# Attention with the values stationary and the turned probabilities moving, in the second block's first layer

**Profile.** One profiled execution on the slowest core, in us unless ns is written; L12 is line 12 of the kernel. 1 busy time (PEld: TensorE's weight loads), 2 busy tenths in 40 slices (PEclk: granted clock), 3 DMA queues, 4 the chain that ended last, 5 costly groups with the idle time before them and its releaser, 6 DMA issues. The chain is left out here.

```text
span 1133.9 us, 17977 instructions
## 1 busy us (share of the span) xinstructions
PE 1097.7 (97%) x7052; PEld 948.2 (84%) x7052; DVE 750.8 (66%) x1456; ACT 550.6 (49%) x986; POOL 44.5 (4%) x55
## 2 busy tenths in 40 slices
PE   8999999999999999999999999999999999999996
PEld 6877879899887877889999988898876887989865
DVE  4765756655555566776888888789777653834475
ACT  5543845444444543855444444435457623623273
POOL 1000001000000000000000000100300000000000
PEclk9999999999999999999999999999999999999999
DMA  9668055555554568045556546343335037864000
GB/s 340 236 207 307 2 154 181 177 194 187 186 180 160 186 193 321 2 149 188 167 192 206 188 161 200 102 149 112 110 140 187 2 112 261 196 171 138 30 18 39
DMA packets 52536, 182.30 MB, mean 161 GB/s; under 512 B 18661, under 2 KB 31333, under 8 KB 32869
## 3 DMA queue, kind: packets, MB, share of 16 engines
q1 hardware_dynamic: 52452, 181.16, 48.5%
HBM read 178.26 MB, written 2.89 MB: 160 GB/s over the span
## 5 line engine op out<-in xcount | busy, mean ns | idle before, releaser
L224 DVE TENSOR_TENSOR w_lo<-ring,w_hi 128x1024 fp32r<-128x1024 f32 x260 | 317.1, 1224 | 214.1 <-ACT w_hi L218 211.5
L218 ACT CAST w_hi<-ring 128x1024 fp32r<-128x1024 f32 x260 | 271.5, 1052 | 323.1 <-PE banks L280 319.1
L280 PE MATMUL banks<-shared_hi,w_hi 128*128 128x256 f32 (+1 forms) x448 | 134.0, 299 | 0.0
L280 PE MATMUL banks<-shared_lo,w_hi 128*128 128x256 f32 (+1 forms) x448 | 133.7, 298 | 0.0
L280 PE MATMUL banks<-shared_hi,w_lo 128*128 128x256 f32 (+1 forms) x448 | 133.6, 298 | 0.0
L280 PE MATMUL banks<-w_hi,u_hi 128*128 128x512 f32 x256 | 100.6, 393 | 0.0
L280 PE MATMUL banks<-w_lo,u_hi 128*128 128x512 f32 x256 | 100.4, 392 | 0.0
L280 PE MATMUL banks<-w_hi,u_lo 128*128 128x512 f32 x256 | 100.3, 392 | 0.0
L280 PEld LDWEIGHTS banks<-shared_hi,w_lo 128*128 128x128 f32 x448 | 85.7, 191 | 2.6
L280 PEld LDWEIGHTS banks<-shared_hi,w_hi 128*128 128x128 f32 x448 | 85.7, 191 | 2.5
L280 PEld LDWEIGHTS banks<-shared_lo,w_hi 128*128 128x128 f32 x448 | 85.7, 191 | 2.4
(11 more groups left out here) (401 smaller groups left out, 2257.0 us busy)
## 6 DMA issues: line engine op xcount, KB each, us to landing
ring<-in_w_up SPq DMA_DIRECT2D x32, 1024.0 KB, 5.1
ring<-in_w_down SPq DMA_DIRECT2D x32, 1024.0 KB, 5.1
ring<-in_w_in SPq DMA_DIRECT2D x24, 1024.0 KB, 6.4
ring<-in_ab_ada SPq DMA_DIRECT2D x12, 1024.0 KB, 5.2
ring<-in_cd_ada SPq DMA_DIRECT2D x12, 1024.0 KB, 5.1
ring<-in_cd_in SPq DMA_DIRECT2D x12, 1024.0 KB, 8.9
ring<-in_w_out SPq DMA_DIRECT2D x8, 1024.0 KB, 6.9
ring<-in_ab_in SPq DMA_DIRECT2D x16, 512.0 KB, 4.8
```

Of the source, the lines that this page charges most:

```text
L218: nc.scalar.copy(w_hi[:, n % PARTS, :], part_source(key, q)).then_inc(hi_ready, 1)
L224: nc.vector.tensor_tensor(w_lo[:, n % PARTS, :], part_source(key, q), w_hi[:, n % PARTS, :].bitcast(F32), ALU.subtract).then_inc(part_read ...
L280: mm = nc.tensor.matmul(dst, a, b, start=first_one and i == 0, stop=last_one and i == 2, skip_group_check=shares_bank)
```

**Timings so far.**

- time of the profiled execution: 1135.69 us
- its span: 1133.9 us
- granted TensorE clock, mean: 0.995
- TensorE busy: 1097.7 us (97%)
- VectorE busy: 750.8 us (66%)
- ScalarE busy: 550.6 us (49%)
- conversion of one part of the weights (L218, ScalarE): 260 times, mean 1052 ns
- subtraction for its low part (L224, VectorE): 260 times, mean 1224 ns

**Task.**

```python
def layer_ab(x, xc, c, c_ctx, w_ada, ...):
    ...                                    # conditions, norms, projection u = h @ w_in; uc for the context
    y_b = blocked_attn(q, concatenate([ck, k], axis=1), concatenate([cv, v], axis=1))   # 256 rows, 512 keys
    y_a = conformer_conv(u[..., :A_WIDTH], u[..., A_WIDTH:AB_Q_OFF], conv_w, conv_b, ln_g, ln_b)
    y = concatenate([y_a, y_b], axis=-1) * silu(z)
    x = x + gate * (y @ w_out)
    ...                                    # the same for the context's 256 rows, whose attention sees 256 keys

def dense_attn(q, k, v):                   # what blocked_attn does for each block of 128 rows
    s = einsum('bqkgd,bskd->bkgqs', qg, k) * dh ** -0.5
    p = softmax(s, axis=-1)
    return einsum('bkgqs,bskd->bqkgd', p, v)
```

**Patch.**

`attend` is replaced, in this layer, by `attend_by_feature`. The probabilities are turned by a plain product with a diagonal matrix of the inverse sums (`spread` writes it on VectorE) instead of a transpose, so the turned probabilities come out scaled. The values (128x64) are the stationary operand and the turned probabilities move, 128 columns at a time; two heads write to the lower and the upper 64 partitions of one bank. The products run eight units behind the scores. The result is already features by rows, so `out_project` leaves out its 16 transposes and gates straight from the banks; the first half of the heads is gated within the attention. The first two parts of the output weights are split at the end of the attention's stage instead of at the start of `out_project`. The units are ordered by key and value head.

```diff
-        next_key = {"ab_out": "cd_in", "cd_in": "cd_out", ("ffn", DEPTH - 1): "ab_in"}
+        next_key = {"attended": "ab_out", "ab_out": "cd_in", "cd_in": "cd_out", ("ffn", DEPTH - 1): "ab_in"}
...
-                    if attended is not None:
-                        for g in range(4):
-                            for t in range(4):
-                                mm = nc.tensor.transpose(banks[:, 4 + g, t * P:(t + 1) * P],
-                                                         mixed[:, t, BANK + g * P:BANK + (g + 1) * P], ident[:])
-                            mm.then_inc(turned_here, 1)
-                    else:
+                    if attended is None:
...
                         if attended is not None and q == 0:
-                            gate(0)
+                            gate(1)
+                            gate(3)
                         split_own(split_lo, dve, key, q)
...
+        def attend_by_feature(units, probs, probsT, diagonals, finals, gate_chunk, aside, aside_scalar, next_key):
...
+            SCALE, TURN, VALUES = 2, 3, 8
...
+                    def turn(i):
+                        pe.wait_ge(probs_ready, i + 1)
+                        pe.wait_ge(diagonal_ready, i + 1)
+                        if i >= 2:
+                            pe.wait_ge(turned_copied, i - 1)
+                        for r, (_, _, c0, n, _, _) in enumerate(units[i]["rows"]):
+                            for c in range(c0, c0 + n, P):
+                                mm = nc.tensor.matmul(banks[:, T + i % 2, c:c + P], probs[i % HELD][:, c:c + P],
+                                                      diagonals[i % DIAGONALS][:, r, :], start=True, stop=True)
+                        mm.then_inc(probs_turned, 1)
+
+                    def values(i):
+
+                        pe.wait_ge(turned_copied, i + 3)
+                        if i >= HALF_UNITS:
+                            pe.wait_ge(gate_done, i % 2 + 1)
+                        pair = (i, i + 2)
+                        for r in range(len(units[i]["rows"])):
+                            n_chunks = len(units[i]["rows"][r][4])
+                            for c in range(n_chunks):
+                                for u in pair:
+                                    _, _, c0, _, vs, out = units[u]["rows"][r]
+                                    mm = nc.tensor.matmul(out, vs[c], probsT[u % TURNED][:, c0 + c * P:c0 + (c + 1) * P],
+                                                          start=c == 0, stop=c == n_chunks - 1)
+                        mm.then_inc(values_ready, 1)
+
+                    scores(0)
+                    for i in range(n_units + VALUES + 2):
+                        if i % 2 == 1 and i + 1 < n_units:
+                            scores(i + 1)
+                            if i == 1:
+                                keep_busy(T + 1, 10)
+                        if i >= VALUES and i % 4 == 0 and i - VALUES < n_units:
+                            values(i - VALUES)
+                        if i >= VALUES and i % 4 == 2 and i - VALUES < n_units:
+                            values(i - VALUES - 1)
+                        if TURN <= i < n_units + TURN:
+                            turn(i - TURN)
+                    keep_busy(0, 4)
...
+                    def spread(w):
+
+                        if w >= DIAGONALS:
+                            dve.wait_ge(probs_turned, w - DIAGONALS + 1)
+                        for r in range(len(units[w]["rows"])):
+                            last = nc.vector.tensor_scalar(diagonals[w % DIAGONALS][:, r, :], ident[:],
+                                                           inverse[:, w % 3, r:r + 1], None, ALU.mult)
+                        last.then_inc(diagonal_ready, 1)
...
+                        if i == HALF_UNITS + 7:
+                            for j in range(2):
+                                dve.wait_ge(values_ready, HALF_UNITS // 2 - 1 + j)
+                                gate_chunk(j).then_inc(gate_done, 1)
+                    advance(more)
+                    for q in range(AHEAD):
+                        split_lo(dve, next_key, q)
...
+                    for i in range(n_units + TURN):
+                        if i < n_units:
+                            exponential(i)
+                        if i >= TURN:
+                            copy_turned(i - TURN)
+                        advance(more, 1)
+                    advance(more)
+                    for q in range(AHEAD):
+                        split_hi(act, next_key, q)
...
-                    for i in range(B_HEADS // 2):
-                        lanes = [slice(kv * HD, (kv + 1) * HD) for kv in range(B_KV)]
+                    for g in range(B_KV):
+                        pairs = [(i, kv) for i in (2 * g, 2 * g + 1) for kv in range(B_KV)]
...
+                                l, to = slice(kv * HD, (kv + 1) * HD), banks[i % 2 * HD:(i % 2 + 1) * HD, 6 + kv, :]
...
-                        attend(units, (proj[:, 0:3, 0:BANK], sb3("probsT", [P, 2, BANK])) + sums2,
-                               finish_conv, finish_conv_scalar)
+                        attend_by_feature(units, [proj[:, t, 0:BANK] for t in range(4)],
+                                          [mixed[:, t, BANK:2 * BANK] for t in range(4)] + [probsT[:, i, :] for i in range(2)],
+                                          [diagonal[:]] + [spare_rows[:, d, :].rearrange("p (r n) -> p r n", r=2)
+                                                           for d in range(2)],
+                                          sums2, gate_chunk, finish_conv, finish_conv_scalar, "ab_out")
```

More of the change, by code:

```diff
@@ L966, in high @@
                     def high(g):
-                        act.wait_ge(gate_done, g + 1)
+                        if g % 2 == 1:
+                            act.wait_ge(gate_done, g // 2 + 1)
                         nc.scalar.copy(y_hi[:, 4 + g, :], gated_y[g]).then_inc(high_ready, 1)
@@ L975, in _ @@
                         split_own(split_hi, act, key, q)
-                        if attended is not None and q == 0:
-                            high(0)
                         if attended is not None and q == 1:
-                            for g in range(1, 4):
+                            for g in range(4):
                                 high(g)
@@ L1030, in gate @@
                     def gate(g):
-                        dve.wait_ge(turned_here, g + 1)
-                        nc.vector.scalar_tensor_tensor(out=gated_y[g], in0=banks[:, 4 + g, :], scalar=0.5, in1=silu_z[g],
+                        nc.vector.scalar_tensor_tensor(out=gated_y[g], in0=banks[:, 6 + g // 2, :], scalar=0.5, in1=silu_z[g],
                                                        op0=ALU.mult, op1=ALU.mult).then_inc(gate_done, 1)
@@ L1047, in _ @@
                         if attended is not None and q == 0:
-                            gate(0)
+                            gate(1)
+                            gate(3)
                         split_own(split_lo, dve, key, q)
-                        if attended is not None and q == 0:
-                            gate(1)
-                            low(0)
                         if attended is not None and q == 1:
[L1054 to L1058, removed]
+                            for g in range(4):
+                                low(g)
                         if beside and q == 1:
@@ L1395, in _, with values_of, scores, note @@
                         finish_scalar(act, i, y_ready, high_ready)
+        def attend_by_feature(units, probs, probsT, diagonals, finals, gate_chunk, aside, aside_scalar, next_key):
+            nmax, total, inverse = finals
+            n_units = len(units)
+            HELD, TURNED, DIAGONALS = len(probs), len(probsT), len(diagonals)
+            S, T = 0, 4
+            SCALE, TURN, VALUES = 2, 3, 8
+            SUMS = 6
+            HALF_UNITS = n_units // 2
+            def values_of(u):
+                return 2 * (u // 4) + u % 2 + 1
+            with stage("scores_ready", "max_ready", "probs_ready", "diagonal_ready", "probs_turned", "turned_copied",
+                       "values_ready", "dve_step", "gate_done", "aside_vector", "aside_done") as (
+                    scores_ready, max_ready, probs_ready, diagonal_ready, probs_turned, turned_copied,
+                    values_ready, dve_step, gate_done, aside_vector, aside_done), nc.Block() as block:
+                @block.tensor
+                def _(pe):
+                    def scores(i):
+                        if i >= 3:
+                            pe.wait_ge(probs_ready, i - 2)
+                        n_rows = len(units[i]["rows"])
+                        for r in range(n_rows):
+                            for u in (i, i + 1):
+                                qT, kT, c0, n, _, _ = units[u]["rows"][r]
+                                mm = nc.tensor.matmul(banks[:, S + u % 4, c0:c0 + n], qT, kT, start=True, stop=True)
```

(92 more changed lines are left out.)

**Outcome.** About level: a run takes 0.39% more time than it did.

After the change the kernel takes 1139.82 us, the median of 5 runs (1138.76 to 1140.34), against 1135.54 us before (by then five runs, 1134.69 to 1136.04): 4.28 us more, ratio 1.0039 with a 95% interval of 1.0027 to 1.0051. The profiled execution took 1138.76 us, with a span of 1136.9 us and a mean granted clock of 0.996, against 0.995 before.

A forecast was written before the change was run, and what follows sets the result against it. The prediction took TensorE to bound the kernel in the attention; +0.5 us over twelve periods, 0.5 to 1.5 us gained at the projection and 0.5 us lost to lag were summed to about -0.3 us: 1135.2 us, range 1132.0 to 1138.6.

The forecast's parts named there:

- TensorE bounds the attention: Second block's first attention: TensorE starts work on two units every 3.77 us, and that work fills the period.
- The dearer turns and the cheaper products cancel: Attention, per two units: turns by a diagonal cost 0.9 us more, products with the values about 0.9 us less.
- the period stays near 3.8 us: Attention: TensorE's time for two units stays near 3.8 us, over twelve periods a change of perhaps +0.5 us.
- VectorE and ScalarE have slack: Attention: VectorE's work is no longer than before, ScalarE's is the same, and both had slack; no size given.
- The rival of the prediction: Turns waiting for diagonals, or splits delaying the stage's end: 0.3 us more per period, near 1139 us; slower by over 0.2%: 0.25.
- The projection starts 0.5 to 1.5 us sooner: Output projection: 16 transposes and the wait for split weights go, splits end the stage later; gain 0.5 to 1.5 us.
- The products' lag costs 0.5 us: Attention: products eight units behind leave TensorE less to do at the start and more at the end, costing 0.5 us.
- The sum, -0.3 us: Whole kernel: periods, projection and lag together give about -0.3 us, 1135.2 us; chance of within 0.2% 0.47.

**Why the prediction was wrong.**

The forecast was 1135.2 us, no difference, with a range of 1132.0 to 1138.6; measured were 1139.82 us, 4.28 us slower than before. The forecast went by the period, the time that TensorE needs for two units of the attention, and expected it to stay near 3.8 us. It rose from 3.77 to 4.26 us.

The main cause is that the array now changes its shape (64x128 for scores, 128x128 for turns, 128x64 for products) four times in a period instead of twice. So the new products do not give back what the dearer turns cost. With the turn by a plain product put alone into the kernel before, the period was 4.77 us, 1.00 more, and the kernel took 1146.47 us. The new form of the products gives back 0.51 us of that per period, where its records (the entries of the trace, 0.11 us each) would give back 0.92. A kernel with the same work and six more changes of shape per period had a period of 5.30 us and took 1150.96 us: 0.17 to 0.19 us for each change. At that price the 22 changes that the stage gained cost about 4 us, an estimate from these two runs. By the traces the attention grew by 4.98 us to its end (in its middle 2.7 of 3.44 us lie at changes of shape, an estimate), and the output projection behind it started 1.37 us sooner.

- *TensorE bounds the attention.* Right: before and after, its rows in the middle of the attention follow without idle time.
- *The dearer turns and the cheaper products cancel.* Right for the records: a turn's eight at 0.112 us instead of four at 0.109 make 0.92 us more for two units, and the products' eight pairs at 0.109 us instead of sixteen at 0.112 make 0.92 us less.
- *So "the period stays near 3.8 us".* This is the step that failed. The lengths of bursts of weight loads, 0.97 us for a turn (taken as 0.86 to 0.97) and 0.85 us for the products, were taken for the time to the next start, which was 1.09 and 1.02 us. A burst says little of that time: the old products' loads also lasted 0.97 us, with 0.84 us to the next start, as the first load ran ahead under products of the same shape. The later attention, whose products have the new form, showed 1.02 us from its products (1086.40) to the next turn (1087.42) in the trace before; there the wait was put down to VectorE, and the sum had no term for it. With plain product turns alone in the kernel before, where no change of shape is added, a turn took 0.94 to 1.00 us, near the forecast; in the changed kernel the new shape of the products added the rest.
- *VectorE and ScalarE have slack.* Right: TensorE's waits in the attention after the change name neither diagonals nor copies. The rival of the prediction, turns that wait for their diagonals or splits of the weights that hold up the end, had nearly the right time, 1139 us, but by luck: no turn waited for its diagonal, and though the wait for the splits grew from 0.60 to 1.42 us, the projection started sooner.
- *The projection starts 0.5 to 1.5 us sooner.* Right: 2.58 us instead of 3.95 from the end of the attention's work to the first product, 1.37 us less.
- *The products' lag costs 0.5 us.* Too small: the start of the attention gained 0.84 us and the end lost 2.38, 1.54 us together. Of the 2.38 about 1.3 us are records that moved there from the start, and about 1.3 us are changes of shape, nine instead of one (estimates from the two traces). The start also holds 2.43 us of filler, products whose result is not used, which the change adds and the sum left out; it stood mostly where TensorE would have waited and cost 0.5 us at most.
- *The sum, -0.3 us.* Its terms, +0.5 for the periods, 0.5 to 1.5 gained at the projection and 0.5 lost by the lag, give 0.0 in the middle; the 0.3 us do not matter beside the period.

What the trade would have brought without its expensive half is shown: with the probabilities scaled by VectorE and turned by transposes again, all else as changed, the kernel took 1132.99 us, 0.9978 of before (0.9968 to 0.9989), though all changes of shape remained. The rest of the change is a gain; the diagonal in the turn spends more than that gain.

Fewer changes could not be turned into time here. With turns and products grouped the period fell to 4.07 us, and with products alone grouped to 4.09 us, but both took what the changed kernel takes, 1139.92 and 1139.66 us, as new waits, the longest of them for a late diagonal, took the gain back or nearly so.

**What to carry to other kernels.**

Cost a TensorE sequence from start to start, not by the lengths of its bursts, and count how often consecutive products use the array in another shape; short groups of products paid for each such change here. Putting a scale into a transpose by a diagonal saves VectorE work (0.28 us for a diagonal instead of 0.48 us for scaling 512 columns) but doubles the f32 records on TensorE, which was a loss here, where TensorE is the bound and VectorE has room. An order with fewer changes must be checked at the ends of the pipeline as well as in its middle.

**What the runs showed of the hardware.**

- A change of the array's shape cost 0.17 to 0.19 us with f32 products of 128 moving columns, whichever of the two shapes 128x128 and 128x64 came first: the next group started 0.20 us after the last record instead of 0.11, and its second record came 0.15 (128x64) or 0.21 us (128x128) after its first. Behind the scores the next group was late as well: it started 0.31 us after the last record of 256 columns, or 0.52 us after one of 512, where the scores' own pairs of records follow each other after 0.22 and 0.43 us.
- At a change of shape the first weight load started with its product (both at 892.64 us); without one it started 0.11 us ahead, under the product before it (886.90 and 887.01 us before the change).
- Another bank and other operands of the same shape cost nothing: before the change a turn's last transpose and the next product started 0.109 us apart.
- An f32 turn of a 128x128 chunk was one record of 0.109 us as a transpose and two of 0.112 us as a product.
- Two 128x64 products side by side ran as pairs started 0.007 us apart, a pair every 0.109 us.
